# Leaving out TensorE's idle products in three attentions, in the third mixer's front and at two borders

## The chip, the core and the metric

One program runs on one core of a Trainium2 chip. The metric is device time of one execution in microseconds (us); lower is better. TensorE (PE, with its weight loads PEld), VectorE (DVE), ScalarE (ACT), GpSimd (POOL) and the DMA queues work beside each other and meet through semaphores. TensorE's clock has two levels, 1.2 and 2.4 GHz; the profile shows what was granted as a share of the full one, so 1.00 is 2.4 GHz and 0.50 is 1.2 GHz.

## What is computed

The reference is a chain of three transformer layers on 256 tokens of width 1024, in float32:

```
x = x + rmsnorm(mixer1(rmsnorm(x))) ; x = x + rmsnorm(relu(h w_ff1)^2 w_ff2)        # M1, F0
x = x + 0.5 swiglu(rmsnorm(x)); x = x + window_attention(rmsnorm(x)); x = x + 0.5 swiglu(...)   # F1, MA, F2
x = x + 0.5 swiglu(rmsnorm(x)); x = x + latent_attention(rmsnorm(x)); x = x + 0.5 swiglu(...)   # F3, MB, F4
```

`mixer1` joins a gated spatial product, a causal attention with a decay (6 heads) and an attention over 256 memory tokens (4 heads). `window_attention` has 16 heads with a relative bias and a sink for each head. `latent_attention` has 16 heads whose queries and keys come through a low-rank projection, are normed and turned by rope. Every attention is scores, softmax, product with the values.

## The kernel before

The stages run in the order M1, F0, F1, MA, F2, F3, MB, F4. Every engine has one list of instructions, written by hand in that order; where an engine needs another's result it waits on a semaphore, and everything behind the wait waits too. The feed-forward stages (F0 to F4) stream blocks of weights of 1 MB through six buffers: SyncE loads them, ACT rounds each to a high part (L232), DVE forms the low part (L239), and TensorE multiplies high and low parts with those of the tokens (L262 to L264, L286, L290).

An attention works through pairs of heads. In turn `n` of `attention_tensor` (L739) TensorE makes the scores of pair `n` (`scores_tensor`, L706), turns the probabilities of pair `n-2` (`turn_tensor`, L719) and multiplies those of pair `n-3` with the values (`values_tensor`, L731). Before the scores of pair `n` it waits on `negmax_ready`: DVE must have read the scores of pair `n-1` out of the same banks (`max_vector`, L821). ACT makes the exponentials (L770) and DVE the probabilities (L832, L835). In MB each turn also transposes queries and keys (`turn_qk_tensor`, L1157 and L1164), which ACT and DVE copy out (L1173, L1184) before the scores may start.

At a border between stages TensorE transposes the new x (`plain_tensor_turn`, L475), half by half, as DVE finishes each half. Behind M1 and F0 the stage's output is normed before it is added to x (ACT squares, POOL's power, then DVE at L619 and L641), and TensorE waits for that twice, once for each 128 tokens.

In five places the kernel has TensorE do products whose result nobody reads, which the code calls `keep_busy` (L256, the matmul at L258): the identity times 256 columns of a constant, into a part of PSUM that is free at that point. One such product shows as two records in the trace, since it is float32. No other engine waits for it. Where and how many:

```
TURN_IDLE = {2: (0, 3), 3: (1, 2)}                                     # L462: into F0, into F1
attention_tensor(heads_m1, ..., idle={2: 4, 3: 2})                     # L2259: M1, turns 2 and 3
attention_tensor(heads_a, ..., idle={2: 2, 3: 3}, idle_bank=5)         # L2349: MA, turns 2 and 3
keep_busy(7, 4)                                                        # L2412: MB's front
attention_tensor(heads_b, ..., idle={0: 3, 1: 2, 2: 2, 3: 2})          # L2438: MB, turns 0 to 3
```

That is 6 in M1, 3 into F0, 3 into F1, 5 in MA, 4 in MB's front and 9 in MB's attention: 30 products. In a turn of an attention they stand ahead of the scores, so ahead of the wait on `negmax_ready`. Into F0 the three stand between the two halves of the transposes, and into F1 one stands ahead of them and two between the halves.

Of the kernel before, what the change touches and what calls it, by code (L numbers as in the profile page):

```python
# [15 lines left out]
TOK = TT * P  # L16
# [14 lines left out]
def build(nc, i, out):  # L31
# [80 lines left out]
    with ExitStack() as ctx:  # L112
        def sb(name, shape, dt=F32):
            return ctx.enter_context(nc.sbuf_tensor(name, shape, dt))
# [22 lines left out]
        ident = sb("ident", [P, P])  # L137
        tri = sb("tri", [P, 3 * P])
# [6 lines left out]
        ps = ctx.enter_context(nc.psum_tensor("ps", [P, 8, 512], F32))  # L145
# [62 lines left out]
        def parts(b):  # L208

            return [home(ring, b).rearrange("p (k n) -> p k n", k=shape(b)[0]) for ring in (w_hi, w_lo)]  # L210
# [42 lines left out]

        def keep_busy(bank, count, at=0):  # L256
            for _ in range(count):
                nc.tensor.matmul(ps[:, bank, at:at + TOK], ident[:, :], tri[:, 0:TOK], start=True, stop=True, skip_group_check=True)  # L258

        def product(to, still, moving, start, stop):  # L260

            nc.tensor.matmul(to, still[0], moving[0], start=start, stop=False, skip_group_check=True)  # L262
            nc.tensor.matmul(to, still[0], moving[1], start=False, stop=False, skip_group_check=True)  # L263
            return nc.tensor.matmul(to, still[1], moving[0], start=False, stop=stop, skip_group_check=True)  # L264
# [122 lines left out]
        def turned(n, k):  # L387

            if n < 2:
                bank, half = k // 2, k % 2  # L390
            else:
                bank, half = (2 if n in (2, 5, 8) else 0) + (k if k < 6 else k - 2), k // 6
            return ps[:, bank, half * TOK:(half + 1) * TOK]
# [63 lines left out]
        def x_halves(r, t, half):  # L457
            return 4 * r + 2 * t + half + 1
# [5 lines left out]
        def plain_tensor_turn(n):  # L464
            ahead, amid = TURN_IDLE.get(n, (0, 0))
            spare = 2 if n == 2 else 0
            keep_busy(spare, ahead, TOK)
            for t in range(TT):
                if t and amid:
                    nc.tensor.wait_ge(x_ready, x_halves(n - 2, 0, 1))  # L470
                    keep_busy(spare, amid, TOK)
                for half in range(2):
                    nc.tensor.wait_ge(x_ready, x_halves(n - 2, t, half))
                    for k in range(4 * half, 4 * half + 4):
                        last = nc.tensor.transpose(turned(n, k)[:, t * P:(t + 1) * P], x[:, t, k * P:(k + 1) * P], ident[:, :])  # L475
                        if t == TT - 1:
                            last.then_inc(h_psum, 1)
# [258 lines left out]
        def pairs_of(heads):  # L736
            return [heads[n:n + 2] for n in range(0, len(heads), 2)]

        def attention_tensor(heads, between=None, after=None, begun=0, idle={}, idle_bank=None):  # L739

            pairs = pairs_of(heads)
            for n in range(len(pairs) + 3):
                keep_busy(idle_bank or 4 + (heads[0].e // 2 + 1) % 2, idle.get(n, 0))
                if begun <= n < len(pairs):
                    scores_tensor(pairs[n])
                if between:
                    between(n)
                if 2 <= n < len(pairs) + 2:
                    turn_tensor(pairs[n - 2])
                if n >= 3:  # L750
                    values_tensor(pairs[n - 3])
                if after:
                    after(n)
# [1388 lines left out]
        def _(tensor):  # L2142
# [131 lines left out]
            def out_pair(stage, pair, t):  # L2274
                r, pairs_ahead = {"a_out": (3, 5), "b_out": (6, 13)}[stage]
                nc.tensor.wait_ge(o_lo_ready, pairs_ahead + pair + 1)
                last = out_rows(r, first[stage] + pair // 2, pair, t, pair == 0, pair == KD - 1)
                if pair % 2 and t == TT - 1:
                    last.then_inc(block_used, 1)
# [74 lines left out]
            if "MB" in STAGES:  # L2354
                plain_tensor_turn(7)
                def turn_latent(n, chunks):
                    tensor.wait_ge(cn_ready, n)
                    for k in chunks:
                        for t in range(TT):
                            col = (k - chunks[0]) * TOK + t * P  # L2360
                            last = nc.tensor.transpose(ps[:, 7, col:col + P], cn[:, t, k * P:(k + 1) * P], ident[:, :])
                    last.then_inc(c_turned, 1)

                tokens_out_first(first["b_in"], 6, 56)


                b = first["b_in"] + 1
                tensor.wait_ge(hi_ready, b + 1)
                hi, lo = parts(b)

                def query_down(t, k, token_part, weights, begin=False, end=False):
                    return nc.tensor.matmul(ps[:, 5, t * TOK:(t + 1) * TOK], token_part[:, k, t * P:(t + 1) * P], weights[:, k, :],
                                            start=begin, stop=end, skip_group_check=True)

                for t in range(TT):
                    for k in range(KD):
                        query_down(t, k, h_hi, hi, begin=(t, k) == (0, 0))
                        query_down(t, k, h_lo, hi)
                tensor.wait_ge(lo_ready, b + 1)
                for t in range(TT):  # L2380
                    if t:
                        turn_latent(1, [2])
                    for k in range(KD):
                        last = query_down(t, k, h_hi, lo, end=k == KD - 1)
                last.then_inc(block_used, 1)

                up = first["b_up"]

                def keys_values(t, c):
                    hi, lo = parts(up)  # L2390
                    cols = slice(512 * c, 512 * c + 512)
                    return product(ps[:, 4 * t + c, :], (kv_hi[:, 0, t * P:(t + 1) * P], kv_lo[:, 0, t * P:(t + 1) * P]),
                                   (hi[:, 0, cols], lo[:, 0, cols]), True, True)

                tensor.wait_ge(c_lo, 1)
                tensor.wait_ge(lo_ready, up + 1)
                for c in range(4):
                    last = keys_values(0, c)
                last.then_inc(up_half, 1)
                tensor.wait_ge(c_squares, 6)  # L2400
                keys_values(1, 0)
                keys_values(1, 1)

                turn_latent(2, [0, 1])
                keys_values(1, 2)
                tensor.wait_ge(c_lo, 2)
                keys_values(1, 3).then_inc(block_used, 1)
                tensor.wait_ge(up_scalar, 1)
                tokens_out(up + 1, lambda t, c, w: ps[:, 2 + 2 * t + c // 512, 0:w], half_done=up_half,
                           before=lambda: tensor.wait_ge(up_scalar, 3), of=query_latents)  # L2410
                tokens_out(up + 2, lambda t, c, w: ps[:, t, 0:w], of=query_latents)
                keep_busy(7, 4)  # L2412
                tensor.wait_ge(kc_ready, 2)
                tensor.wait_ge(q_roped_first, 1)
                tensor.wait_ge(q_roped, 1)
                turn_qk_tensor(0)
                tensor.wait_ge(q_squares, 4)

                def next_pair(n):
                    turn_qk_tensor(n + 1)  # L2420

                def early_rows_b(n):
                    if n == 7:
                        out_pair("b_out", 0, 0)
                        out_pair("b_out", 1, 0)
                    if n == 8:
                        tensor.wait_ge(negmax_ready, E_B + BH)
                        out_pair("b_out", 0, 1)
                        out_pair("b_out", 1, 1)
                    if n == 9:  # L2430
                        out_pair("b_out", 2, 0)
                        out_pair("b_out", 2, 1)
                        out_pair("b_out", 3, 0)
                        out_pair("b_out", 3, 1)
                        out_pair("b_out", 4, 0)
                        out_pair("b_out", 4, 1)

                attention_tensor(heads_b, next_pair, early_rows_b, idle={0: 3, 1: 2, 2: 2, 3: 2})  # L2438
                late_rows("b_out")
            if "F4" in STAGES:  # L2440
# [27 lines left out]
```

## Time and profile before

| what | value |
|---|---|
| median of 3 runs | 1231.67 us (1231.03 to 1231.72) |
| the profiled execution's own time | 1231.3 us |
| its span, from first to last instruction | 1229.1 us |
| PE busy | 1206.8 us, 98% of the span |
| DVE, ACT, POOL busy | 891.0, 608.6, 105.6 us |
| chain that ended last, share of PE | 90% |
| mean granted clock of TensorE | 1.000 |

The span leaves 2.2 us of the profiled execution outside. Busy time of PE counts a matmul from its start to its modelled end; matmuls overlap, so it is no measure of how much PE could still take. The chain that ended last is followed back from the last instruction, at each step to what released it.

### The profile page before, as it was taken

Reading aid. Unit: us, or ns where it says so; the run is one execution under the profiler, and the core shown is the slowest. Engines: PE = TensorE matmul, PEld = TensorE weight load, DVE = VectorE, ACT = ScalarE, POOL = GpSimd, SP = SyncE. Lnnn points to the kernel's source line nnn. Section 1 sums busy time; section 2 is a strip of 40 time slices with the busy share of each in tenths; the row PEclk is TensorE's granted clock in tenths of the full one; section 3 lists DMA queues with packets and bytes.
Section 4 is the critical chain, followed back from the end, with each engine's and each line's share of the span. In section 5 each row is a group of like instructions: output and inputs, shape, how many; then the busy total and the mean of one; then the engine's idle time right before and its main releaser. Section 6 shows DMA issues by size and latency. Waiting matters only on the chain.

```text
span 1229.1 us, 17287 instructions
## 1 busy us (share of the span) xinstructions
PE 1206.8 (98%) x6738; PEld 1036.6 (84%) x6738; DVE 891.0 (72%) x1092; ACT 608.6 (50%) x767; POOL 105.6 (9%) x170
## 2 busy tenths in 40 slices
PE   7999999999999999999999999999999999999998
PEld 6987788888888888967888888888888877888887
DVE  6846777677977777685877676877676895867665
ACT  6665543444643444676544434544434776544432
POOL 2200300000400000250000000100000530000000
PEclk9999999999999999999999999999999999999999
DMA  7982585556565656443655555756554414655630
GB/s 257 329 244 81 130 281 189 182 195 204 176 228 184 199 178 204 168 138 103 206 184 193 192 184 171 212 178 199 186 177 154 138 35 138 205 187 190 192 115 35
DMA packets 156199, 219.36 MB, mean 178 GB/s; under 512 B 6264, under 2 KB 134332, under 8 KB 156012
## 3 DMA queue, kind: packets, MB, share of 16 engines
q1 hardware_dynamic: 153772, 212.29, 53.2%
q0 software_dynamic: 2368, 6.26, 2.1%
q8 instruction: 40, 0.66, 0.2%
q14 instruction: 19, 0.16, 0.0%
HBM read 213.27 MB, written 5.27 MB: 178 GB/s over the span
## 4 chain that ended last, share of the span: by engine, by line
PE 90%; DVE 4%; ACT 2%; POOL 1%; DMA 1%; issue 1%; SPq 0%; DVEq 0%; ACTq 0%; POOLq 0%
PE ps L286 31%; PE ps L290 16%; PE ps L262 13%; PE ps L263 12%; PE ps L264 12%; PE ps L731 1%; PE ps L706 1%; PE ps L719 1%; PE ps L475 1%; DMA raw<-in_w_in 1%; ACT w_hi L232 0%; DVE w_lo L239 0%; POOL small L419 0%; DMA scratch<-in_ffn_norm 0%; DVE arena L821 0%
## 5 line engine op out<-in xcount | busy, mean ns | idle before, releaser
L232 ACT CAST w_hi<-raw 128x2048 fp32r<-128x2048 f32 (+3 forms) x200 | 374.3, 1875 | 369.3 <-PE ps L290 244.7
L239 DVE TENSOR_TENSOR w_lo<-raw,w_hi 128x2048 fp32r<-128x2048 f32 (+3 forms) x198 | 444.3, 2245 | 154.6 <-ACT w_hi L232 152.2
L286 PE MATMUL ps<-h_both,w_hi 128*128 128x512 f32 x1664 | 401.2, 390 | 0.0
L286 PEld LDWEIGHTS ps<-h_both,w_hi 128*128 128x128 f32 x1664 | 306.8, 188 | 59.5
L290 PEld LDWEIGHTS ps<-h_both,w_lo 128*128 128x128 f32 x1664 | 217.2, 191 | 10.5
L290 PE MATMUL ps<-h_both,w_lo 128*128 128x256 f32 x1664 | 221.1, 283 | 0.0
L262 PE MATMUL ps<-w_hi,act_hi 128*128 128x512 f32 x500 | 195.9, 392 | 1.9 <-DVE act_lo L1250 0.9
L263 PE MATMUL ps<-w_lo,act_hi 128*128 128x512 f32 x500 | 195.3, 391 | 0.0
L264 PE MATMUL ps<-w_hi,act_lo 128*128 128x512 f32 x500 | 194.6, 389 | 0.0
L320 DVE TENSOR_REDUCE arena<-ps 128x512 f32<-128x1024 f32 x104 | 127.2, 1223 | 78.0 <-PE ps L290 77.6
L262 PEld LDWEIGHTS ps<-w_hi,act_hi 128*128 128x128 f32 x500 | 94.1, 188 | 21.5 <-DVE act_lo L2067 1.4
L264 PEld LDWEIGHTS ps<-w_hi,act_lo 128*128 128x128 f32 x500 | 93.9, 188 | 20.0
L263 PEld LDWEIGHTS ps<-w_lo,act_hi 128*128 128x128 f32 x500 | 94.1, 188 | 17.3
L1246 ACT CAST act_hi<-act 128x512 fp32r<-128x512 f32 x60 | 37.3, 622 | 115.9 <-DVE act L1328 94.4
L418 POOL TENSOR_SCALAR rstd<-sums 128x1 f32<-128x1 f32 (+1 forms) x22 | 15.2, 690 | 810.1 <-ACT scratch L407 633.9
L262 PE MATMUL ps<-w_hi,h_both 128*128 128x512 f32 (+3 forms) x208 | 73.8, 355 | 0.9 <-ACT arena L1746 0.8
L263 PE MATMUL ps<-w_lo,h_both 128*128 128x512 f32 (+3 forms) x208 | 71.8, 345 | 0.0
L264 PE MATMUL ps<-w_hi,h_both 128*128 128x512 f32 (+3 forms) x208 | 71.7, 345 | 0.0
L262 PEld LDWEIGHTS ps<-w_hi,h_both 128*128 128x128 f32 x208 | 39.3, 189 | 8.2 <-issue 2.8
L514 DVE TENSOR_TENSOR arena<-arena,row 128x512 f32<-128x512 f32 x60 | 41.5, 692 | 2.8 <-ACT row L511 0.8
L264 PEld LDWEIGHTS ps<-w_hi,h_both 128*128 128x128 f32 x208 | 39.3, 189 | 4.0
L263 PEld LDWEIGHTS ps<-w_lo,h_both 128*128 128x128 f32 x208 | 39.3, 189 | 3.4
(272 smaller groups left out, 1054.0 us busy)
## 6 DMA issues: line engine op xcount, KB each, us to landing
raw<-in_ffn_wg SPq DMA_DIRECT2D x44, 1024.0 KB, 5.3
raw<-in_ffn_wu SPq DMA_DIRECT2D x44, 1024.0 KB, 5.4
raw<-in_ffn_wd SPq DMA_DIRECT2D x44, 1024.0 KB, 4.8
raw<-in_w_ff SPq DMA_DIRECT2D x32, 1024.0 KB, 5.4
raw<-in_a_w_in SPq DMA_DIRECT2D x5, 1024.0 KB, 5.3
raw<-in_w_in SPq DMA_DIRECT2D x4, 1024.0 KB, 12.5
raw<-in_w_out SPq DMA_DIRECT2D x4, 1024.0 KB, 7.9
raw<-in_a_w_out SPq DMA_DIRECT2D x4, 1024.0 KB, 4.9
```

The source lines that it names most:

```text
L232: nc.scalar.copy(home(w_hi, b), raw[:, b % RAW, 0:n]).then_inc(hi_ready, 1)
L239: nc.vector.tensor_tensor(home(w_lo, b), raw[:, b % RAW, 0:n], home(w_hi, b).bitcast(F32), ALU.subtract).then_inc(lo_ready, 1)
L262: nc.tensor.matmul(to, still[0], moving[0], start=start, stop=False, skip_group_check=True)
L263: nc.tensor.matmul(to, still[0], moving[1], start=False, stop=False, skip_group_check=True)
L264: return nc.tensor.matmul(to, still[1], moving[0], start=False, stop=stop, skip_group_check=True)
L286: return nc.tensor.matmul(ps[:, bank + f, :], hi[:, k, f * P:(f + 1) * P], h_both[:, k, :, :].rearrange("p a b -> p (a b)"), start=wait_h ...
L290: return nc.tensor.matmul(ps[:, bank + f, 0:TOK], lo[:, k, f * P:(f + 1) * P], h_both[:, k, 0, :], start=wait_h is not None and k == 0, st ...
L320: return nc.vector.tensor_reduce(to.rearrange("p (f t) -> p f t", f=2), ps[:, bank:bank + 2, :].rearrange("p f (h t) -> p f t h", h=2), AX ...
L418: pool_then(nc.gpsimd.tensor_scalar(to, sums_of, 1.0 / count, eps, ALU.mult, ALU.add))
L475: last = nc.tensor.transpose(turned(n, k)[:, t * P:(t + 1) * P], x[:, t, k * P:(k + 1) * P], ident[:, :])
L514: return nc.vector.tensor_tensor(to.rearrange("p (f t) -> p f t", f=2), source.rearrange("p (f t) -> p f t", f=2), row_of_both, ALU.mult)
L1246: nc.scalar.copy(act_hi[:, buf, :], act[:, buf, :]).then_inc(hidden_hi[st], 1)
```

## The change

The helper `keep_busy` and its four calls are taken out. The tables of counts stay in the code and are no longer read for anything; the wait on `x_ready` that stood ahead of the products between the halves stays.

```diff
-        def keep_busy(bank, count, at=0):
-            for _ in range(count):
-                nc.tensor.matmul(ps[:, bank, at:at + TOK], ident[:, :], tri[:, 0:TOK], start=True, stop=True, skip_group_check=True)
...
             spare = 2 if n == 2 else 0
-            keep_busy(spare, ahead, TOK)
             for t in range(TT):
                 if t and amid:
                     nc.tensor.wait_ge(x_ready, x_halves(n - 2, 0, 1))
-                    keep_busy(spare, amid, TOK)
...
             for n in range(len(pairs) + 3):
-                keep_busy(idle_bank or 4 + (heads[0].e // 2 + 1) % 2, idle.get(n, 0))
                 if begun <= n < len(pairs):
                     scores_tensor(pairs[n])
...
                 tokens_out(up + 2, lambda t, c, w: ps[:, t, 0:w], of=query_latents)
-                keep_busy(7, 4)
                 tensor.wait_ge(kc_ready, 2)
```

What it does to TensorE's list in M1, around turn 2 (L706 scores, L719 transposes of probabilities, L2237 transposes of the gated product, L258 the idle products). Before:

```order
L706 MATMUL ps<-arena 128x256 [waits negmax_ready,bias_out]
L706 MATMUL ps<-arena 128x256 x3
L258 MATMUL ps<-tri,ident 128x256 x4
L706 MATMUL ps<-arena 128x128 [waits negmax_ready]
L706 MATMUL ps<-arena 128x128
L706 MATMUL ps<-arena 128x256 x2
L2237 MATMUL ps<-ident,arena 128x128 [waits oa_ready]
```

After, with the lines of the changed file (700 for 706, 2230 for 2237):

```order
L700 MATMUL ps<-arena 128x256 [waits negmax_ready,bias_out]
L700 MATMUL ps<-arena 128x256 x3
L700 MATMUL ps<-arena 128x128 [waits negmax_ready]
L700 MATMUL ps<-arena 128x128
L700 MATMUL ps<-arena 128x256 x2
L2230 MATMUL ps<-ident,arena 128x128 [waits oa_ready]
```

The four products between the scores of pair 1 and those of pair 2 are gone; the wait on `negmax_ready` stands directly behind the scores of pair 1.

The same in MB, from the end of the front (L264) to the scores of pair 1 (L1157 and L1164 are the transposes of queries and keys). Before:

```order
L264 MATMUL ps<-w_hi,act_lo 128x512
L258 MATMUL ps<-tri,ident 128x256 x4
L1157 MATMUL ps<-ident,arena 96x128 [waits q_roped,q_roped_first,kc_ready]
L1157 MATMUL ps<-ident,arena 96x128 x3
L1164 MATMUL ps<-ident,scratch 96x128 x4
L258 MATMUL ps<-tri,ident 128x256 [waits q_squares]
L258 MATMUL ps<-tri,ident 128x256 x2
L706 MATMUL ps<-arena 128x128 [waits q_out,negmax_ready]
```

After (L260, L1150, L1157 and L700 for L264, L1157, L1164 and L706):

```order
L260 MATMUL ps<-w_hi,act_lo 128x512
L1150 MATMUL ps<-ident,arena 96x128 [waits q_roped,q_roped_first,kc_ready]
L1150 MATMUL ps<-ident,arena 96x128 x3
L1157 MATMUL ps<-ident,scratch 96x128 x4
L700 MATMUL ps<-arena 128x128 [waits q_out,negmax_ready,q_squares]
```

Each wait that stood behind idle products now stands behind the last real one, and the wait on `q_squares` moves to the scores. Nothing else changes its place, on any engine.

## Rows read from the trace of the kernel before

**Rows 1.** The page: PE's busy time, and the granted clock in 40 slices.

```profile
PE 1206.8 (98%) x6738; PEld 1036.6 (84%) x6738; DVE 891.0 (72%) x1092; ACT 608.6 (50%) x767; POOL 105.6 (9%) x170
...
PEclk9999999999999999999999999999999999999999
```

**Rows 2.** PE's waits: engine, line, waited for: us in total, times, longest.

```profile
PE ps L449 <- DVE arena L443: 7.5, 1, 7.5
PE ps L706 <- DVE small L821: 2.7, 3, 1.2
PE ps L706 <- DVE arena L1184: 1.9, 3, 1.3
```

**Rows 3.** The idle products' line: count, min/median/max ns, first and last start.

```profile
L258 PE MATMUL ps<-tri,ident x60: 377/379/483, 89.5 to 995.5; 128*128 128x256 f32 x60
```

**Rows 4.** PE's timeline at the program's start: start us, us, engine, line, operation [idle before].

```profile
7.54 1.94 PE L449 MATMUL ps<-ident,arena 128*128 128x128 f32 x8 [7.54 <-DVE arena L443]
9.92 0.38 PE L2147 MATMUL ps<-ident,scratch 72*128 72x72 f32 x1 [0.43 <-DMA scratch<-in_ffn_norm]
...
12.67 0.41 PE L263 MATMUL ps<-w_lo,w_hi 128*128 128x256 f32 x1
12.89 0.41 PE L264 MATMUL ps<-w_hi,w_lo 128*128 128x256 f32 x1
...
13.71 0.28 PE L263 MATMUL ps<-w_lo,w_hi 128*128 128x256 f32 x1
13.83 0.28 PE L264 MATMUL ps<-w_hi,w_lo 128*128 128x256 f32 x1
```

**Rows 5.** Timeline at the program's end: PE's last product.

```profile
1225.49 0.39 PE L264 MATMUL ps<-w_hi,act_lo 128*128 128x512 f32 x1
```

**Rows 6.** Windows at the end: stretch, us, engines' busy time, granted clock, DMA.

```profile
1228.00:1228.50 0.50, 0.00 (x0) 0.00 (x0) 0.00 (x0) 0.00 (x0) 0.00 (x0) 1.00 0.48 176
1228.50:1229.10 0.60, 0.00 (x0) 0.00 (x0) 0.00 (x0) 0.00 (x0) 0.00 (x0) 0.54 0.00 0
```

**Rows 7.** PE's timeline in M1, around turn 2.

```profile
88.46 1.13 PE L706 MATMUL ps<-arena 64*128 64x256 f32 x8
89.53 1.99 PE L258 MATMUL ps<-tri,ident 128*128 128x256 f32 x8
92.39 0.93 PE L706 MATMUL ps<-arena 64*128 64x128 f32 x8 [0.87 <-DVE small L821]
```

**Rows 8.** PE's timeline into F0.

```profile
129.28 1.03 PE L475 MATMUL ps<-ident,x 128*128 128x128 f32 x8
...
132.27 1.31 PE L475 MATMUL ps<-ident,x 128*128 128x128 f32 x8 [0.66 <-DVE x L619]
```

**Rows 9.** PE's timeline in MB, from the front's last product to the scores of pair 1.

```profile
978.65 0.39 PE L264 MATMUL ps<-w_hi,act_lo 128*128 128x512 f32 x1
...
981.44 0.62 PE L1157 MATMUL ps<-ident,arena 128*96 128x128 f32 x4 [0.67 <-DVE arena L1201]
...
985.62 0.60 PE L1164 MATMUL ps<-ident,scratch 128*96 128x128 f32 x4
...
988.43 0.90 PE L706 MATMUL ps<-arena 96*128 96x128 f32 x5 [1.35 <-DVE arena L1184]
```

**Rows 10.** Timeline in MA, turn 3, PE and what it waits for on DVE.

```profile
536.14 0.98 PE L719 MATMUL ps<-ident,post_gain 128*128 128x128 f32 x6 [0.67 <-DVE post_gain L835]
...
536.96 1.46 PE L258 MATMUL ps<-tri,ident 128*128 128x256 f32 x6
...
538.38 0.08 DVE L821 DVE_READ_ACCUMULATOR2_ANT small<- 128x1 f32 x1
...
538.51 0.93 PE L706 MATMUL ps<-arena 64*128 64x128 f32 x8
```

**Rows 11.** PE's timeline into F1, the two halves of the transposes.

```profile
312.26 1.32 PE L475 MATMUL ps<-ident,x 128*128 128x128 f32 x8 [0.17 <-DVE x L641]
...
314.92 1.32 PE L475 MATMUL ps<-ident,x 128*128 128x128 f32 x8 [0.47 <-DVE x L641]
```

## Prediction

> **What bounds the kernel now.** I read the page first. PE is busy 98% of the span and its granted clock reads full level in every slice [rows 1]; the chain that ended last lies on PE for 90%. So a microsecond taken from PE in the feed-forward stages is a microsecond of the kernel, and a microsecond in which PE runs at its lower level costs about half of itself. Then PE's waits: behind the first instruction there is hardly any that is long. DVE lets it wait 1.3 us at the most in the attentions, 4.6 us in all in six waits [rows 2]. But that list shows what the idle products leave of the waits: 60 records of 379 ns lie in them [rows 3], at a spacing of 1.99 / 8 = 0.25 us [rows 7], together 15 us of PE's time, about 1.2% of the span. The question is whether these 15 us are on the path, and what PE's clock does when they are gone.
>
> **What they cost now: nothing.** In M1 eight records run from 89.53 to 91.52, and then PE still waits 0.87 us for DVE [rows 7]. Into F0 0.66 us of waiting are left behind six records, in MB's front 0.67, in MB's turn 1 1.35 [rows 8, 9]; into F1 0.17 and 0.47 [rows 11]. The tightest kind of place is turn 3 of MA: the records end at 538.42, DVE's last step ends at 538.38 + 0.08 = 538.46, the scores start at 538.51 [rows 10]; DVE is later than the products, by 0.04 us. So without them the next real instruction starts where it did, since what it waits for doesn't come from PE's idle products. I put this gain at 0, and at most at 0.2 us for all places together (four places without a remaining wait, 0.05 us each, the distance from DVE's end to the scores in [rows 10]).
>
> **What the waits become.** Without the products PE stands idle from the modelled end of the last real instruction to the next one:
>
> - M1 turn 2: 88.46 + 1.13 = 89.59 to 92.39, 2.80 us [rows 7].
> - MB's front: 978.65 + 0.39 = 979.04 to 981.44, 2.40 us [rows 9].
> - MB turn 1: 985.62 + 0.60 = 986.22 to 988.43, 2.21 us [rows 9].
> - Into F0: 129.28 + 1.03 = 130.31 to 132.27, 1.96 us [rows 8].
> - MA turn 3: 536.14 + 0.98 = 537.12 to 538.51, 1.39 us, behind a wait of 0.67 us just ahead of it [rows 10].
> - Into F1: 312.26 + 1.32 = 313.58 to 314.92, 1.34 us, behind a shorter stretch ahead of the first half [rows 11].
>
> The five other sets (M1 turn 3, MA turn 2, MB turns 0, 2, 3) leave about a microsecond each by the same reading.
>
> **What the clock does with such stretches.** The trace shows one fall: PE's last product ends at 1225.49 + 0.39 = 1225.88 [rows 5], the clock is at 1.00 up to 1228.50 and at about half behind it [rows 6]. So 2.62 us of idle time, behind a long dense stretch, were enough. On the other side, waits of up to 1.35 us with idle products and real work around them left it at 1.00 [rows 1, 2]. M1's 2.80 us is longer than the stretch that brought the fall; 2.40, 2.21 and 1.96 lie nearer to 2.62 than to 1.35; MA and F1 stand at 1.35 but have a second stretch close by. I therefore count a fall at the four long ones and at one of the two others: 5 falls.
>
> **What a fall costs.** The start of the program shows PE at the lower level: eight transposes take 1.94 us there [rows 4] and 1.03 us at the full one [rows 8]; products follow each other by 12.89 - 12.67 = 0.22 us and later by 13.83 - 13.71 = 0.12 us. The ratio is 1.85, so in a stretch t at the lower level PE loses 0.46 t of its work. (The clock column has no entry of its own for these first microseconds; the durations tell the level.) How long the level stays down once there is work: at the start at least 1.0 us (from 12.3, where the last short wait ends, to 13.3) and at most 5.8 us (from the first transpose at 7.54); from the instruction at 9.92 behind the wait of 0.43 us it is 3.4 us [rows 4]. That gives 0.5 us, 2.7 us and 1.6 us for a fall. The nearest to these places is the middle one, work with short waits in it. I take 1.2 us, less than 1.6, because the next wait on DVE (six with 4.6 us in all [rows 2]) hides part of what PE is late by. What is late behind that is the feed-forward stage, where PE has no slack to catch up, so the delay stays to the end.
>
> **Sum.** 5 x 1.2 = 6.0 us lost, 0 gained. The profiled execution becomes 1231.3 + 6.0 = 1237.3; its time lies 0.4 us under the median of 1231.67, so for a median run I forecast 1237.7 us, 0.5% slower. At 0.5 us for each of four falls the loss is 2.0, at 2.7 us for each of six it is 16.
>
> **Rivals.**
>
> *The clock never falls.* The idle stretches are all broken by real work within 2.80 us, and unlike at the program's end PE is working again on both sides of them. If the level survives M1's 2.80 us it survives all the shorter ones; that stretch decides. Then the waits are the same as before with nothing in them, and the time is 1231.3 to 1231.7: no change. For it speaks that 1.35 us did nothing [rows 2, 9], against it that 2.62 us did [rows 5, 6]. The Trainium skill (TensorE: Matmul & The Clock Gate, section Why this matters for your kernels) gives such a rule: it asks to avoid idle gaps between bursts of products, and the gap from which it warns is longer than every one listed above; by that page the change would cost nothing. The fall at the end came behind a shorter gap than the page's, so here the row decides, and the page gets a chance but not the forecast. I give this case 0.20.
>
> *Only the two longest bring it down* (M1 and MB's front): 2 x 1.2 = 2.4 us, 1234.1. About 0.2% of this kernel, 2.5 us, is what a measurement can tell from no change, so this case is half "same" and half "slower". 0.13.
>
> *The level stays down through an attention.* The first transposes of the program ran at the lower level for several microseconds in spite of being back to back but for 0.43 us [rows 4]; MB has more waits than that from its front to its last idle product (978.65 to 995.5, 17 us [rows 3, 9]), and so has MA, for which I put half as long, an estimate. If the clock is down for these 26 us and, a guess, six tenths of that is work of PE on the path, it costs 26 x 0.46 x 0.6 = 7.2 us on top of the forecast: about 1237.7 + 7.2 = 1245. Against it: PE's real work in MB between waits is dense. 0.10.
>
> *The products held something up.* Where no wait is left behind them [rows 10] the scores could start earlier by the 0.2 us above. That is far below what can be told. Faster by more would need a fault in how the trace places the waits: 0.02.
>
> That the change doesn't do what it says can be left out: PE's list has none of the 60 records any more and is otherwise the same.
>
> **How the numbers follow.** The forecast with three to six falls, 1235 to 1240, gets 0.55; only two falls 0.13; no fall 0.20; the long stay 0.10; a gain 0.02. Slower by over 0.2%: 0.55 + 0.10 + half of 0.13 = 0.72. Within 0.2%: 0.20 + half of 0.13 = 0.26. Faster: 0.02. As both "no change" and "slower" hold much of the chance, the forecast's own range is 1234 to 1240. The range for 8 in 10 runs from no fall at all, 1231.4, to six falls at 2.0 us, 1231.7 + 12 = 1243.7, rounded to 1244; the long stay and the dear end of the price lie above.
>
> **What would show it.** In the profile of the changed kernel: no L258 group; PE's waits for DVE grow from 4.6 us by about the products' 15 us, with single waits of 2.8, 2.4, 2.2 and 2.0 us where the list above has them; the granted clock under 1.00 behind M1's turn 2, into F0, and from MB's front on, and 1.00 in the middle of F0 to F4; behind each such stretch products at a spacing of 0.22 us in place of 0.12 for a few microseconds; the distance from the first matmul of one stage to that of the next longer by 1 to 2 us in M1, F0, MA and MB, and the same in F2 and F3. A mean clock of 1.000 and the same stage lengths would make the first rival right; a clock at half through most of MB the third. The forecast is wrong in its price if the falls are there and a stage is longer by under 0.5 or over 2.7 us for each.

## The result, and the profile after

| | before | changed |
|---|---|---|
| median of 14 runs each | 1231.70 us (1231.03 to 1232.72) | 1234.34 us (1232.37 to 1240.68) |
| mean of these runs | 1231.7 us | 1235.0 us |
| mean granted clock of a run | 1.000 (the profiled one, and all 90 runs of this kernel beside the experiments below) | 0.988 to 0.997 |
| profiled execution, its own time and span | 1231.3, 1229.1 us | 1240.7, 1238.5 us |

The changed kernel takes 1.0027 of the time of before, 95% interval 1.0020 to 1.0034: 2.5 to 4.2 us. Its runs also spread over 8 us, where those of before spread over 2, and the profiled execution is the slowest of the fourteen; it shows the mechanism at its largest, and its own loss of 9 us isn't the median's.

The page of the changed kernel, busy time of PE, granted clock in 40 slices, and the chain that ended last by engine:

```profile
PE 1205.5 (97%) x6678; PEld 1036.6 (84%) x6678; DVE 891.6 (72%) x1092; ACT 608.5 (49%) x767; POOL 103.8 (8%) x170
...
PEclk9999999999999999999999999999999979999999
...
PE 93%; DVE 3%; ACT 2%; issue 0%; DMA 0%; POOL 0%; SPq 0%; ACTq 0%; DVEq 0%; POOLq 0%
```

Against [rows 1] the 60 records are gone, and the clock has a slice below nine tenths. PE's busy time has hardly shrunk, though 15 us of products are gone: real work took longer. The chain that ended last lies on PE for 93%, before for 90%. PE's waits of the changed kernel (engine, line, waited for: us, times, longest; L700, L1150, L469, L713 are the former L706, L1157, L475, L719, and L1177, L1194 the former L1184, L1201):

```profile
PE ps L700 <- DVE small L814: 6.3, 4, 2.8
PE ps L700 <- DVE arena L1177: 2.5, 3, 1.2
PE ps L1150 <- DVE arena L1194: 2.4, 1, 2.4
PE ps L469 <- DVE x L613: 2.0, 1, 2.0
PE ps L469 <- DVE x L635: 2.0, 2, 1.4
```

The single waits of 2.8, 2.4, 2.0 and 1.4 us stand in M1, ahead of MB's first transposes, into F0 and into F1, where the products were; against [rows 2] the first row grew from 2.7 to 6.3 us. What the clock did behind them, in windows of the changed kernel (stretch, its us, busy time of PE, PEld, DVE, ACT, POOL with counts, granted clock, DMA):

```profile
89.50:92.30 2.80, 0.06 (x2) 0.00 (x0) 2.80 (x17) 1.99 (x9) 1.32 (x2) 1.00 0.98 289
93.00:96.20 3.20, 3.20 (x17) 2.73 (x14) 0.80 (x4) 1.02 (x5) 0.00 (x0) 0.50 0.09 31
134.00:137.20 3.20, 3.20 (x14) 3.10 (x15) 2.73 (x7) 2.47 (x7) 0.81 (x1) 0.50 0.00 0
318.30:321.50 3.20, 3.20 (x15) 2.88 (x14) 2.66 (x8) 2.84 (x8) 0.52 (x1) 0.50 0.03 5
543.60:546.80 3.20, 3.20 (x16) 1.91 (x14) 3.13 (x17) 1.36 (x7) 2.82 (x7) 0.50 0.37 100
987.30:1004.20 16.90, 13.45 (x49) 10.79 (x48) 11.22 (x38) 8.12 (x22) 11.32 (x20) 0.50 0.01 1
1005.00:1020.00 15.00, 14.66 (x115) 12.28 (x113) 14.86 (x62) 12.92 (x47) 0.00 (x0) 1.00 0.24 72
```

Five stretches at 0.50, in M1, into F0, into F1, in MA, and a long one in MB; each comes behind an idle stretch, as PE starts again or within 0.9 us behind that. What the level does to the work, in PE's timeline of the changed kernel (start us, us, engine, line, operation [idle before]), MB's scores at the lower and at the full level and, between stages, the instructions that answer to rows of before:

```profile
88.42 1.13 PE L700 MATMUL ps<-arena 64*128 64x256 f32 x8
...
130.81 1.03 PE L469 MATMUL ps<-ident,x 128*128 128x128 f32 x8
...
315.15 1.32 PE L469 MATMUL ps<-ident,x 128*128 128x128 f32 x8 [0.60 <-DVE x L635]
...
540.46 0.98 PE L713 MATMUL ps<-ident,post_gain 128*128 128x128 f32 x6 [0.62 <-DVE post_gain L828]
542.83 1.11 PE L700 MATMUL ps<-arena 64*128 64x128 f32 x8 [1.39 <-DVE small L814]
...
986.37 0.61 PE L1150 MATMUL ps<-ident,arena 128*96 128x128 f32 x4 [2.43 <-DVE arena L1194]
...
988.83 2.90 PE L700 MATMUL ps<-arena 96*128 96x128 f32 x8 [1.30 <-ACT arena L1169]
...
1005.59 1.55 PE L700 MATMUL ps<-arena 96*128 96x128 f32 x8 [0.34 <-DVE arena L1177]
...
1234.84 0.39 PE L260 MATMUL ps<-w_hi,act_lo 128*128 128x512 f32 x1
```

The same eight scores take 2.90 us at the lower level and 1.55 at the full one. Laid beside [rows 7, 8, 11, 9, 5], the delay is -0.04 us at M1's turn 1 (88.42 for 88.46), 1.53 at the first transposes into F0 (130.81 for 129.28), 2.89 into F1 (315.15 for 312.26), 4.93 at MB's first transposes (986.37 for 981.44) and 9.35 at the last product (1234.84 for 1225.49). So this execution lost 1.57 us in M1, 1.36 into F0, 2.04 into F1 and in MA together (1.43 and 0.61, by MA's first scores, 531.94 for 527.62), and 4.42 in MB. A feed-forward stage gives hardly any of it back: behind the fall into F0 the delay is 2.94 us (141.03 for 138.09), and at F0's end it is 2.89.

### The profile page after: what moved, and what is told of

It reads as the page before. It is cut to its first block, busy times and chain, and to the rows that moved or that the text cites. A ratio compares the mean times of both kernels' runs of the same rounds, so it can differ in the third digit from the quotient of the medians.

```text
span 1238.5 us, 17171 instructions
## 1 busy us (share of the span) xinstructions
PE 1205.5 (97%) x6678; PEld 1036.6 (84%) x6678; DVE 891.6 (72%) x1092; ACT 608.5 (49%) x767; POOL 103.8 (8%) x170
## 4 chain that ended last, share of the span: by engine, by line
PE 93%; DVE 3%; ACT 2%; issue 0%; DMA 0%; POOL 0%; SPq 0%; ACTq 0%; DVEq 0%; POOLq 0%
PE ps L282 31%; PE ps L286 16%; PE ps L258 13%; PE ps L259 13%; PE ps L260 13%; PE ps L700 2%; PE ps L725 1%; PE ps L713 1%; PE ps L469 1%; DMA scratch<-in_ffn_norm 0%; PE ps L1150 0%; PE ps L1157 0%; PE ps L982 0%; PE ps L983 0%; POOL small L415 0%
## 5 line engine op out<-in xcount | busy, mean ns | idle before, releaser
L258 PE MATMUL ps<-w_hi,act_hi 128*128 128x512 f32 x500 | 195.8, 392 | 1.9 <-DVE act_lo L1243 0.9
L260 PE MATMUL ps<-w_hi,act_lo 128*128 128x512 f32 x500 | 194.6, 389 | 0.0
L258 PEld LDWEIGHTS ps<-w_hi,act_hi 128*128 128x128 f32 x500 | 94.1, 188 | 21.4 <-DVE act_lo L2060 1.4
L260 PEld LDWEIGHTS ps<-w_hi,act_lo 128*128 128x128 f32 x500 | 93.9, 188 | 20.0
L258 PE MATMUL ps<-w_hi,h_both 128*128 128x512 f32 (+3 forms) x208 | 73.6, 354 | 0.3 <-ACT arena L1739 0.3
L260 PE MATMUL ps<-w_hi,h_both 128*128 128x512 f32 (+3 forms) x208 | 71.7, 345 | 0.0
L258 PEld LDWEIGHTS ps<-w_hi,h_both 128*128 128x128 f32 x208 | 39.3, 189 | 6.9 <-issue 2.8
L260 PEld LDWEIGHTS ps<-w_hi,h_both 128*128 128x128 f32 x208 | 39.3, 189 | 4.0
```

## The experiments

Theory A: the loss comes through the granted clock alone, place by place, and only in executions in which it falls there. Theory B: a long wait costs something by itself. Theory C: nearly all of it is MB. Every run has its mean granted clock beside its time, so the runs of one kernel can be parted into those with a fall (below 1.000) and those without: a stay of 3.3 us at the lower level, the shortest in the profiles below, takes 0.0013 off the mean, so it shows in the third digit. In the tables "loss" is the mean over runs less the mean of before on the same chip.

**One place at a time.** Four kernels, each the kernel before with one place changed:

```diff
-            attention_tensor(heads_m1, gated_turn, early_rows_m1, idle={2: 4, 3: 2})              # e1_m1
+            attention_tensor(heads_m1, gated_turn, early_rows_m1, idle={})
-        TURN_IDLE = {2: (0, 3), 3: (1, 2)}                                                        # e2_borders
+        TURN_IDLE = {}
-                attention_tensor(heads_a, ..., idle={2: 2, 3: 3}, idle_bank=5)                    # e3_ma
+                attention_tensor(heads_a, ..., idle={}, idle_bank=5)
-                keep_busy(7, 4)                                                                   # e4_mb
+                keep_busy(7, 0)
-                attention_tensor(heads_b, ..., idle={0: 3, 1: 2, 2: 2, 3: 2})
+                attention_tensor(heads_b, ..., idle={})
```

> The kernel before without M1's six idle products alone (turns 2 and 3); all other idle products stay. Theory A, the loss comes only through falls of the clock: in runs where the clock falls behind M1's turn 2 (mean clock 0.997 to 0.998) the time is 1.2 to 1.6 us above before, in runs without a fall (mean clock 1.000) it is equal within 0.2 us; since the idle stretch of 2.8 us is the longest of all, a fall in at least half of the runs, so 0.6 to 1.5 us on the median. Theory B, PE restarts slowly behind a long wait or the waits grow by themselves: every run later by the same 0.5 to 0.8 us, whatever its clock. Theory C, the median loss of 2.6 us lies almost all in MB: under 0.3 us here.

> The kernel before without the idle products into F0 and into F1 alone (three each). Theory A: falls in some runs only; each fall costs 1.2 to 1.3 us (as at these borders in the changed kernel's profile), so runs spread over 0, 1.2 and 2.5 us above before and sort by their mean clock; median 0.5 to 1.5 us. Theory B: the same 0.5 to 0.8 us in every run. Theory C: under 0.3 us.

> The kernel before without MA's five idle products alone. Theory A: the stretch left is 1.39 us, so a fall in under half of the runs, about 0.8 us each; median 0 to 0.5 us. Theory B: about 0.5 us in every run. Theory C: under 0.3 us.

> The kernel before without the idle products of MB's front (4) and MB's turns 0 to 3 (9) alone. Theory A: a fall in most runs, 1.2 us where the level stays down briefly and up to 4.4 us where it stays down as long as in the changed kernel's profile (17 us); median 1 to 2 us, with a wide spread that follows the mean clock. Theory B: 1 us in every run without spread. Theory C: 2 to 2.6 us, the whole of the loss.

| without the products of | ratio of times, 95% interval | loss, us | runs with a fall | loss in those | loss in the others |
|---|---|---|---|---|---|
| M1 | 1.0011 (1.0002 to 1.0020) | 1.54 | 10 of 11 | 1.68 | 0.17 (one run) |
| both borders | 1.0006 (0.9997 to 1.0015) | 0.87 | 7 of 11 | 1.36 | 0.01 |
| MA | 1.0002 (0.9993 to 1.0011) | 0.14 | 4 of 11 | 0.71 | -0.18 |
| MB | 1.0015 (1.0006 to 1.0024) | 1.68 | 11 of 11 | 1.68 | none |

Alone, the ratios of the borders and of MA are no measured difference. Parted by the clock they are clear: at the borders the four runs at 1.000 took 1231.64 to 1232.11 us, and the seven below it 1232.65 to 1233.59, with nothing in between. An execution without a fall is as fast as before (1231.84 us in the mean) although its waits are just as empty. That is against theory B. The four losses add up to 4.2 us; with about 0.25 us of uncertainty in each this agrees with the 3.25 us of the whole change (uncertain by 0.5). C falls too: MB is 40% of the sum.

The granted clock in one profile of each, in windows with the columns as above, in the order M1, borders, MA, MB:

```profile
93.20:103.30 10.10, 8.69 (x40) 6.57 (x42) 6.00 (x29) 5.61 (x20) 0.00 (x0) 0.50 0.15 52
```

```profile
133.80:137.10 3.30, 3.30 (x14) 2.91 (x14) 3.09 (x9) 2.95 (x7) 0.00 (x0) 0.50 0.00 0
```

```profile
539.00:542.30 3.30, 3.30 (x18) 2.13 (x18) 3.23 (x17) 1.39 (x8) 2.92 (x7) 0.50 0.37 103
```

```profile
981.70:988.30 6.60, 5.39 (x20) 4.42 (x21) 4.80 (x13) 3.15 (x3) 6.10 (x7) 0.50 0.00 1
```

M1 can stay down for 10 us, longer than in the changed kernel's profile. Not all of that execution's loss is the clock's: it was 1.37 us late already ahead of M1's turns (L2229 at 87.01 us for 85.64), behind two waits of 0.93 us for the split of a block of weights at 31 and 37 us, a place that the edit doesn't touch. From there to F0 it lost 2.99 us more. In the profile without the borders' products the one fall cost 1.49 us (0.30 us late at the first transposes into F0, 1.79 at the last product). In the execution of the second window nothing fell into F1, though the products there were gone as well (the same view, same kernel):

```profile
313.00:320.00 7.00, 5.05 (x32) 3.70 (x32) 6.66 (x12) 4.86 (x11) 2.42 (x4) 1.00 0.39 136
```

That one stretch brings a fall in one execution and not in the next is shown by the counts of the table and, in profiles, by MB's front below.

**MB taken apart.** Only the front's products out (`keep_busy(7, 0)`), and only those of the turns (`idle={}`):

> The kernel before without the four idle products of MB's front alone (those of MB's turns 0 to 3 stay). All of MB lost 1.7 us in the mean, with a fall in every run and 8.5 us at the lower level. Theory F, the idle stretch of the front (2.4 us) brings the fall and the turns without products only keep the level down: a fall in most runs, but a short one, since the turns' products stay: 3 to 5 us at the lower level, 0.5 to 1.0 us lost. Theory G, the front alone makes MB's loss: 1.5 to 1.8 us.

> The kernel before without the nine idle products of MB's turns 0 to 3 alone (those of the front stay). Theory F: the stretch of 2.2 us in turn 1 brings a fall in about half of the runs or more, with 3 to 7 us at the lower level: 0.5 to 1.2 us lost; with the front's loss it adds up to about 1.7 us. Theory G: under 0.3 us, nearly all runs without a fall.

| without the products of | ratio, 95% interval | loss, us | runs with a fall | loss in those | loss in the others |
|---|---|---|---|---|---|
| MB's front | 1.0002 (0.9993 to 1.0011) | 0.26 | 8 of 11 | 0.44 | -0.23 |
| MB's turns 0 to 3 | 1.0011 (1.0002 to 1.0020) | 1.24 | 7 of 11 | 1.98 | -0.04 |

Theory F holds in its split: together 1.50 us, as against 1.68 for both; the front alone isn't MB's loss (G). But the front lost half of what F gave it (0.26 for 0.5 to 1.0), although a fall came in most runs. The profiled execution had none, so where the others fell isn't seen. PE's timeline behind the front, first with all of MB's products out, then with the front's alone:

```profile
981.93 1.06 PE L1157 MATMUL ps<-ident,arena 128*96 128x128 f32 x4 [2.40 <-DVE arena L1201]
```

```profile
982.03 0.62 PE L1157 MATMUL ps<-ident,arena 128*96 128x128 f32 x4 [2.42 <-DVE arena L1201]
```

The wait is the same; the transposes take 1.06 us in the one and 0.62, the full level's time, in the other. Why a fall here should cost so little, the chain of waits of before suggests (start us, us, what):

```profile
980.90 1.99 POOL small L419
982.96 0.28 POOL small L422
983.32 0.23 POOL small L418
983.62 2.00 POOL small L419
985.69 0.26 POOL small L422
986.12 0.35 DVE act L821
```

Up to 986 us POOL's powers for the queries' norms bound the path, so PE at half speed there has time. In the turns that follow it has less: PE waits 1.35 us ahead of turn 1's scores [rows 9], then 0.18 and 0.37 us. That this is the reason was argued from the chain and not tested. In the profile of the kernel without the turns' products the level is down at turn 1 (windows with the columns as above; then PE's timeline):

```profile
985.30:988.50 3.20, 3.20 (x13) 2.42 (x11) 1.61 (x9) 1.45 (x2) 2.95 (x4) 0.50 0.01 3
```

```profile
982.17 0.61 PE L1157 MATMUL ps<-ident,arena 128*96 128x128 f32 x4 [0.71 <-DVE arena L1201]
...
984.64 2.39 PE L706 MATMUL ps<-arena 96*128 96x128 f32 x8 [1.42 <-ACT arena L1176]
986.83 1.06 PE L1157 MATMUL ps<-ident,arena 128*96 128x128 f32 x4
...
991.12 0.60 PE L1157 MATMUL ps<-ident,arena 128*96 128x128 f32 x4
```

The fall came behind the 1.42 us ahead of the first scores, and not behind the stretch of turn 1 that F named. It cost 0.57 us: the first transposes are 0.73 us late (982.17 for 981.44), those of turn 2 1.30 (991.12 for 989.82). This is the mildest of the seven runs with a fall, with a mean clock of 0.999; the other six read 0.996 or 0.997, and no profile shows where their level was down.

**Which stretches.** Only the long ones kept filled (13 products of 30), and about half of the products everywhere (16 of 30):

```diff
-  M1 {2: 4, 3: 2}  borders {2: (0, 3), 3: (1, 2)}  MA {2: 2, 3: 3}  front 4  MB {0: 3, 1: 2, 2: 2, 3: 2}
+  M1 {2: 4}        borders {2: (0, 3)}             MA {}            front 4  MB {1: 2}                     # e5_long
+  M1 {2: 2, 3: 1}  borders {2: (0, 2), 3: (0, 1)}  MA {2: 1, 3: 2}  front 2  MB {0: 1, 1: 1, 2: 1, 3: 1}  # e6_half
```

> Of the 30 idle products only the 13 in the four long stretches stay: 4 in M1's turn 2, 3 between the halves into F0, 4 in MB's front, 2 in MB's turn 1. Those of the shorter stretches (M1 turn 3, into F1, MA, MB turns 0, 2, 3) go. Theory A1, a stretch of 2 us and more is what brings a fall: mean clock 1.000 in nearly all runs, time equal to before within 0.3 us. Theory A2, stretches of about 1.4 us bring it too (the changed kernel's profile fell into F1 and in MA): falls into F1 and in MA in a third to a half of the runs, 0.8 to 1.3 us each, median 0.4 to 1.0 us above before. Theory B, long waits cost by themselves, is already refuted by runs that had no fall and no loss; it would give 0.4 us in every run.

> About half of the idle products at every place: M1 2 and 1, into F0 2, into F1 1, MA 1 and 2, MB's front 2, MB's turns 1 each (16 of 30). The idle time left is then about 1.9 us in M1's turn 2, 1.4 in MB's front, 1.7 in MB's turn 1, 1.0 into F0. Theory A1: no falls, as no stretch is left of 2 us; time equal within 0.3 us. Theory A2, idle time sums over neighbouring stretches and 1.4 us is enough: falls in a third or more of the runs, in M1 and MB above all, median 0.5 to 1.2 us above before.

The first has falls in 5 of 11 runs, ratio 1.0006 (0.9997 to 1.0015); the runs with one lost 0.94 us in the mean, those without 0.27. The second has them in 6 of 11, ratio 1.0005 (0.9996 to 1.0014), with 1.00 us and 0.00. Neither profiled execution had a fall, so the places aren't known; PE's longest idle stretch between M1 and MB's end is 1.42 us in the first of them and 1.77 in the second. On the time of either alone nothing can be decided, on the clock it can: falls come in about half of the runs though no idle stretch of 2 us is left, so A1 (2 us and more) falls and A2 stands. Whether one stretch of 1.4 us is enough or it takes two neighbours was not parted.

**The cover from the other side.** Every count doubled:

```diff
-  M1 {2: 4, 3: 2}  borders {2: (0, 3), 3: (1, 2)}  MA {2: 2, 3: 3}  front 4  MB {0: 3, 1: 2, 2: 2, 3: 2}
+  M1 {2: 8, 3: 4}  borders {2: (0, 6), 3: (2, 4)}  MA {2: 4, 3: 6}  front 8  MB {0: 6, 1: 4, 2: 4, 3: 4}  # e8_twice
```

> The kernel before with twice as many idle products at every place (60 for 30). It prices the cover: what of a set lies within the wait costs nothing, what stands beyond it delays the real products. From the waits that before leaves behind each set (0.87, 0, 0.66, 0.17, 0.47, 0, 0, 0.67, 0, 1.35, 0.18, 0.37 us) and the sets' lengths (2.0, 1.0, 1.5, 0.5, 1.0, 1.0, 1.5, 1.9, 1.5, 1.0, 1.0, 1.0 us) the excess is about 10 us. Theory A with the cover read rightly: 7 to 11 us slower, clock 1.000. If the products didn't stand on the path even then: under 3 us. If the products of before already delayed something: more than 12 us.

Measured: 1234.70 us, ratio 1.0026 (1.0015 to 1.0037), 3.0 us, clock 1.000 in every run. That is between the cases, at the edge of the lowest. The products beyond the cover do delay the next real instruction; PE's timeline of this kernel in M1:

```profile
89.81 3.72 PE L258 MATMUL ps<-tri,ident 128*128 128x256 f32 x16
93.46 0.93 PE L706 MATMUL ps<-arena 64*128 64x128 f32 x8
...
101.19 0.93 PE L706 MATMUL ps<-arena 64*128 64x128 f32 x8 [0.50 <-DVE small L821]
```

The scores of turn 2 start at 93.46 with no wait left, 1.07 us later than in [rows 7]; 0.29 of that was there already at turn 1 (88.75 for 88.46). Those of turn 3 are 1.79 us late (97.73 for 95.94). But in turn 4 PE waits for DVE again, and the scores are 1.08 us late (101.19 for 100.11): a wait that had 1.21 us before [rows 2] keeps 0.50 and takes up 0.71 of the delay. Summing the excess of twelve sets as if nothing behind them could absorb it gave three times too much.

**The level at the program's start.** The same products put where PE waits for its first operands, nine and then four, since nine proved too many:

```diff
+            keep_busy(6, 9)        # e7_warm; e11_warm4: keep_busy(6, 4)
             norm_tensor_turn(0, mem, turn_gains)
```

> The kernel before with nine idle products more at the very start, behind the wait for the constants, in the time in which TensorE waits for the first normed tokens (from about 3.4 to 7.5 us). At the lower level one takes about 0.46 us, so they end at about 7.5 us. Expected by the clock: the level rises 3 to 5 us earlier than before (which rose at about 13.4 us), and the first products are up to 2 us earlier at 14 us of the span. Theory D, TensorE is not the bound there (the weights of w_in land late, TensorE waits for their split at about 31 and 36 us): time within 0.4 us of before. Theory E, TensorE is the bound from its first instruction: 1 to 2 us faster.

> The kernel before with four idle products more at the start, instead of the nine of the run before, which at 0.75 us each at the lower level ended at 9.95 us and delayed the first transposes by 2.4 us. Four end at about 6.4 us, before the first normed tokens (7.5 us). The level should rise at 7 to 11 us of the span in place of 11 to 16. Theory D, the weights of w_in bound the stretch up to 36 us and not TensorE: time within 0.3 us of before, whatever the clock does. Theory E, TensorE bounds it: 0.5 to 1.5 us faster.

Nine: ratio 1.0004 (0.9995 to 1.0013), four: 1.0003 (0.9994 to 1.0012); 0.55 and 0.32 us later in the mean, no gain in either. PE's timeline at the start with nine:

```profile
3.33 6.78 PE L258 MATMUL ps<-tri,ident 128*128 128x256 f32 x18 [3.33 <-POOL causal L1455]
9.95 1.04 PE L449 MATMUL ps<-ident,arena 128*128 128x128 f32 x8
```

The eight transposes now take 1.04 us instead of 1.94 [rows 4]: the level is up before 10 us. But the nine ended 2.4 us late: the expectation had priced a product by one of its two records. With four they end in time, and the level rises earlier, but it falls again, behind a wait of 1.97 us for the gains' transfer; PE's timeline and windows with four:

```profile
7.44 1.09 PE L449 MATMUL ps<-ident,arena 128*128 128x128 f32 x8 [0.32 <-DVE arena L443]
10.50 0.33 PE L2147 MATMUL ps<-ident,scratch 72*128 72x72 f32 x1 [1.97 <-DMA scratch<-in_ffn_norm]
```

```profile
10.80:13.80 3.00, 2.68 (x13) 2.31 (x12) 1.57 (x4) 2.67 (x7) 0.00 (x0) 0.50 1.04 402
14.20:18.00 3.80, 3.80 (x34) 3.80 (x33) 3.80 (x7) 3.80 (x7) 0.00 (x0) 1.00 0.61 193
```

No gain was seen, which speaks against theory E (0.5 to 2 us to gain), but neither run had both the level up and PE in time. With four, the eight runs whose mean clock shows a fall (in the profiled one it is this fall) lost 0.30 us and the three others 0.39, so the level at the start made no difference that these runs can tell. D's reason, that the weights of w_in set the pace up to 36 us, is supported by ACT's timeline of the kernel before, which waits 3.77 us for them there, but not shown by itself:

```profile
32.56 1.48 ACT L232 CAST w_hi<-raw 128x1536 fp32r<-128x1536 f32 x1 [3.77 <-DMA raw<-in_w_in]
```

PE itself doesn't wait for their split in that execution. In others it does, as in the profile without M1's products, whose start is unchanged:

```profile
30.94 0.44 PE L262 MATMUL ps<-w_hi,h_both 128*128 128x384 f32 x1 [0.93 <-DVE w_lo L239]
```

No version faster than before came out of these runs.

## Why the prediction was right, and what was off

- **The products cost nothing where they stand: right.** Where the clock doesn't fall, a kernel without them is as fast as before within the noise of a few runs: 0.17 (M1, one run), 0.01 (borders), -0.18 (MA), -0.23 (MB's front), -0.04 (MB's turns), 0.27 (long ones kept) and 0.00 us (half).
- **The waits that they leave: right.** 2.8, 2.4, 2.0, 1.4 and, in MA, 1.39 us were measured for 2.80, 2.40, 1.96, 1.34 and 1.39. Only MB's turn 1 is different, 1.00 for 2.21: the profiled execution was at the lower level there and PE late itself.
- **That the clock falls behind them: right.** No run of the fourteen has a mean clock of 1.000. The rival "The clock never falls" is refuted. The rule of the Trainium skill that stood beside it (TensorE: Matmul & The Clock Gate, section Why this matters for your kernels), by which gaps of this length would do no harm, isn't borne out by these runs. MA fell behind 1.39 us with 0.62 us and real work ahead of it.
- **"I therefore count a fall at the four long ones and at one of the two others: 5 falls": this step failed in size.** It is true of the profiled execution (five places) and not of the median one. From the parted runs the chance of at least one fall is 10 in 11 for M1, 7 in 11 for the two borders together, 4 in 11 for MA, and all of 11 for MB: 10/11 + 7/11 + 4/11 + 1 = 2.9 places per execution, where the forecast had M1, F0, one of MA and F1, and two in MB. With MB counted by its two parts (8 and 7 in 11) it is 3.3. The prediction took a property of a stretch for certain that is a matter of chance.
- **"I take 1.2 us" for a fall: about right in the mean, wrong place by place.** M1 1.68 and the borders 1.36 (by run with a fall), MA 0.71, MB's front 0.44, its turns 1.98. That these average near 1.2 is in part luck. The price goes with how long the level stays down and with what stands behind it. Over the 14 runs a line gives 0.32 us for each microsecond at the lower level (worked out from each run's mean clock; 0.27 without the slowest run), where the prediction had 0.46 for PE work on the path throughout. At the border into F0, where dense work follows, 1.49 us for a stay of 3.3 us comes near to that; in MA three of the four runs with a fall read 0.997, so they were down longer than the borders' 0.999, and lost half as much.
- **Sum:** forecast 6.0 us, measured 2.6 between the medians (2.5 to 4.2 by the interval); 2.9 places at 1.2 us would have given 3.5. The median of 1234.34 us lies at the lower edge of the forecast's own range.
- **"Only the two longest bring it down"** gives 1234.1 us and so the nearest number of all, but not the mechanism: the level also fell into F0, into F1, in MA and, with the front's products in place, in MB's turns.
- **"The level stays down through an attention" came true for MB in the profiled execution:** 17 us, 4.4 us lost there, with a time of 1240.7 us against the rival's 1245. The next slowest of the fourteen took 1236.6 us.
- **The gain from products that held something up** was put at 0.2 us at most; no run shows any.

## What to carry to other kernels

Work whose result nobody reads can be free if it lies in a wait, and still be worth its place through TensorE's clock; before taking it out, list the idle stretches that it leaves and what stands behind them on PE. A loss by such falls is a matter of chance from execution to execution: take the mean granted clock of every run beside its time, part the runs by it, and don't read a median's cause off one profile. A delay put into an attention that waits on another engine is partly given back at the next wait; one put into a dense stage is not.

## What the runs showed of the hardware that was not expected

- A stretch of the same length at the same place lets the clock fall in one execution and not in another: behind the 2.4 us of MB's front the transposes ran at the lower level in one profile (1.06 us) and at the full one in the other (0.62 us), and without the borders' products 4 of 11 runs had no fall at all.
- Once down, the level can stay down through work with short waits in it: 17 us in MB and 10 us in M1, with PE busy by the profile 13.45 of 16.90 us and 8.69 of 10.10 us.
